# Order of the first tile's projections, of the weight conversions and of four steady stages in a hybrid encoder layer

**Trace summary.** One profiled execution on the slowest core, in us unless ns is written; L12 is line 12 of the kernel. 1 busy time (PEld: TensorE's weight loads), 2 busy tenths in 40 slices (PEclk: granted clock), 3 DMA queues, 4 the chain that ended last, 5 costly groups with the idle time before them and its releaser, 6 DMA issues.

```text
span 1839.3 us, 31979 instructions; the slowest of 8 cores (1833.2 to 1839.3 us)
## 1 busy us (share of the span) xinstructions
PE 1584.0 (86%) x11048; PEld 960.6 (52%) x11048; DVE 947.7 (52%) x1502; ACT 596.6 (32%) x937; POOL 489.1 (27%) x517
## 2 busy tenths in 40 slices
PE   5546469989999999989998899999998999987991
PEld 4323335567545664466545654566446654564470
DVE  1467116474475746475556637574647545573111
ACT  2334212342433442333323342334233333333101
POOL 2301005000560127001810154013700181016305
PEclk9868779999999999999999999999999999998996
DMA  9999994632557235633554355723562255323431
GB/s 195 196 124 147 125 173 128 177 75 67 172 167 187 62 120 174 200 84 96 173 185 113 86 158 167 186 67 115 172 195 81 94 170 162 121 73 125 155 111 46
DMA packets 68373, 249.40 MB, mean 136 GB/s; under 512 B 8310, under 2 KB 8566, under 8 KB 67484
## 3 DMA queue, kind: packets, MB, share of 16 engines
q1 hardware_dynamic: 55232, 196.86, 35.5%
q0 software_dynamic: 12688, 49.96, 16.3%
q10 hardware_dynamic: 300, 0.55, 0.1%
HBM read 257.49 MB, written 39.87 MB: 162 GB/s over the span
## 4 chain that ended last, share of the span: by engine, by line
PE 79%; DVE 10%; issue 5%; another core or an unknown queue 2%; POOL 2%; DMA 1%; ACT 1%; DVEq 0%; POOLq 0%; ACTq 0%
PE bank L801 33%; PE bank L830 14%; PE bank L630 10%; PE bank L771 6%; PE bank L620 3%; PE bank L780 1%; DVE sb_F L1111 1%; DVE sb_gn L1223 1%; DVE sb_l_st L1046 1%; DMA sb_hT<-x 1%; PE bank L599 1%; PE bank L690 1%; DVE sb_F L1187 1%; PE bank L642 1%
## 5 line engine op out<-in xcount | busy, mean ns | idle before, releaser
L801 PE MATMUL bank<-sb_hT,sb_slot 128*128 128x512 bf16 x2816 | 612.6, 380 | 10.6 <-DVE sb_hT L1254 10.6
L801 PEld LDWEIGHTS bank<-sb_hT,sb_slot 128*128 128x128 bf16 x2816 | 274.8, 98 | 341.9 <-issue 14.7
L830 PE MATMUL bank<-sb_slot,sb_act 128*128 128x256 bf16 x2816 | 334.3, 277 | 12.1 <-DVE sb_act L1274 10.2
L830 PEld LDWEIGHTS bank<-sb_slot,sb_act 128*128 128x128 bf16 x2816 | 275.8, 99 | 58.1 <-issue 19.3
L1274 DVE TENSOR_TENSOR sb_act<-sb_sgf,bank 128x512 bf16<-128x512 f32 x176 | 118.8, 684 | 284.9 <-PE bank L801 278.7
L1012 ACT ACTIVATE sb_sgf<-bank 128x512 f32<-128x512 f32 x176 | 105.1, 597 | 416.6 <-PE bank L801 384.3
L1111 DVE SCALAR_TENSOR_TENSOR sb_F<-sb_pre,sb_cf,sb_F 128x512 f32<-128x512 bf16 x192 | 226.7, 1184 | 18.7 <-ACT sb_F L919 5.3
L630 PE MATMUL bank<-sb_xT,sb_slot 128*128 128x512 bf16 x768 | 177.3, 386 | 13.0 <-DMA sb_slot<-wscr 13.0
L471 POOL TENSOR_TENSOR sb_hb<-sb_hb,sb_cf 128x1024 f32<-128x1024 f32 x64 | 159.5, 2492 | 6.5 <-ACT sb_hb L1023 5.9
L473 POOL TENSOR_TENSOR sb_hb<-sb_hb,sb_cf 128x1024 f32<-128x1024 f32 x64 | 157.2, 2456 | 9.5 <-POOL sb_hb L471 0.4
L524 POOL TENSOR_SCALAR sb_rms<-sb_rss 128x2 f32<-128x2 f32 x33 | 6.3, 191 | 566.3 <-ACT sb_gn L984 566.3
(11 more groups left out here) (209 smaller groups left out, 1763.6 us busy)
## 6 DMA issues: line engine op xcount, KB each, us to landing
sb_slot<-wscr SPq DMA_DIRECT2D x303, 512.0 KB, 4.4
sb_hb<-x SPq DMA_DIRECT2D x32, 512.0 KB, 9.0
y<-sb_hb POOLq DMA_DIRECT2D x32, 512.0 KB, 4.2
wscr<-wp POOLq DMA_DIRECT2D x30, 512.0 KB, 120.9
sb_slot<-wscr SPq DMA_DIRECT2D x32, 384.0 KB, 5.3
sb_hT<-x POOLq DMA_DIRECT2D x32, 256.0 KB, 9.0
sb_slot<-wp POOLq DMA_DIRECT2D x9, 512.0 KB, 21.0
wscr<-sb_slot SPq DMA_DIRECT2D x9, 512.0 KB, 11.9
```

Source lines behind the costliest of these rows:

```text
L801: m = e.matmul(pt, sl[:, kc, cols(jj)], hT[:, kc, :], start=kc == 0, stop=kc == 7)
L830: m = e.matmul(pt[:, 0:256], act_b[:, f, cols(b)], w_, start=f == 0, stop=f == 21)
```

**Timings so far.**

| what | value |
|---|---|
| time, median of 3 runs | 1840.68 us (1840.05 to 1841.87) |
| time of the profiled execution | 1840.35 us |
| its span | 1839.3 us |
| PE busy in the span | 1584.0 us (86%) |
| DVE, ACT, POOL busy | 947.7, 596.6, 489.1 us |
| PE busy, granted clock, DMA share, 0 to 46 us | 25.27 us, 1.00, 0.98 |
| the same, 92 to 138 us | 21.30 us, 0.61, 0.98 |
| the same, 184 to 230 us | 21.35 us, 0.74, 0.97 |
| the same, 230 to 276 us | 31.00 us, 0.77, 0.97 |
| the same, 276 to 322 us | 46.00 us, 1.00, 0.43 |
| the same, 540 to 1780 us (1240 us) | 1158.58 us, 0.99, 0.45 |
| first tile and sample on the chain of waits: projections on PE; convolution (L1111) on DVE | 27 to 72 us; 72 to 103 us |
| second tile's projections on the chain of waits | 194 to 281 us |

**Computes.**

```python
def token_mixers(x, conv_hist, ssm_state, win_k, win_v, ...):
    proj = jnp.einsum('bld,de->ble', x, w_in)
    z, xbc, dt_raw, q, k, v = jnp.split(proj, in_proj_split_points(), axis=-1)
    xbc_hist = jnp.concatenate([conv_hist.astype(xbc.dtype), xbc], axis=1)
    conv = conv_b
    for i in range(CONV_W):
        conv = conv + conv_w[i] * xbc_hist[:, i:i + seq]
    xbc = jax.nn.silu(conv)
    ...
    dt = jax.nn.softplus(dt_raw.astype(f32) + dt_bias.astype(f32))
    y, new_ssm = ssd_scan(xs, dt, a, bm, cm, ssm_state)
    y = gated_rms_norm((y + d_skip[:, None] * xs), z, ssm_norm_w)
    o = band_attention(q, k, v, slopes, attn_sinks)
    out = jnp.einsum('ble,ed->bld', jnp.concatenate([y, o], axis=-1), w_out)
    ...

def trunk_layer(x, ...):
    mix, ... = token_mixers(x, ...)
    h = layer_norm(DEEPNORM_ALPHA * x + mix, ln1_g, ln1_b)
    y = layer_norm(DEEPNORM_ALPHA * h + swiglu(h, w_gate, w_up, w_down), ln2_g, ln2_b)
```

**Patch.** In iteration 1 the convolution inputs (x) are projected first and the convolution follows each of them; k, v, dt, q and z come after, and the sample's initial state (ini) is transposed after dt. The first weight pieces are loaded in that order. POOL converts ten pieces, loads the first six pieces of tile 2 itself, converts twelve more, and issues the twelve down pieces at the stages gu of tile 1. The norm rows are loaded later. In a steady iteration the last x projection comes after the transposes of tile t-1, the first score stage (sc) comes before dta and dtb, the last down block comes after the transposes of tile t+1, and in fa the mask product cbm comes first, after which ACT may copy Btok.

```diff
+FIRST = (5, 6, 7, 8, 4, 2, 3, 0, 1)
...
+        def first_projections():
+
+            out = [("kvh", 1, 0), ("hal", 0, 0), ("hal", 1, 0)]
+            before_ = []
+            for i in range(4):
+                out += [("x", 0, i), ("x", 1, i)]
+                for u in (0, 1):
+                    for c in (2 * i, 2 * i + 1):
+                        out += [("cv", u, c)] + [("cs",) + p for p in before_]
+                        before_ = [(u, c)]
+            out += [("halo", 0, 0), ("halo", 1, 0)] + [("cs",) + p for p in before_]
+            for st, n in (("k", 1), ("v", 1), ("dt", 1), ("kvo", 1), ("q", 2), ("z", 2)):
...
+                if st == "dt":
+                    out.append(("ini", 0, 0))
+            return out
...
-            proj = projections(t) if t < NT else []
-            ORDER += interleave(proj, side, 1) if proj else side
+            proj = first_projections() if t == 1 else projections(t) if t < NT else []
+
+            ORDER += interleave(proj[:-1], side, 1) + proj[-1:] if proj else side
...
-                main = [("dta", t, 0), ("dtb", t, 0)] + sum(ms[:-1], [])
+                main = sum(ms[:-1], [])
+                first = main.pop([item[0] for item in main].index("sc"))
+                main = [first, ("dta", t, 0), ("dtb", t, 0)] + main
...
-                ORDER += interleave(queue, xts) if queue else xts
+                ORDER += interleave(queue[:-1], xts) + queue[-1:] if len(queue) > 1 else xts + queue
...
-            e.dma_start(out=cf[:, L1G:], in_=cf_d[:, L1G:]).then_inc(d_rows, 16)
-            for n in range(P_G, len(LOADS)):
+            for n in range(P_G + RING, len(LOADS)):
                 t, w = LOADS[n]
+                if (t, w) == (1, P_G + 4):
+                    e.dma_start(out=cf[:, L1G:], in_=cf_d[:, L1G:]).then_inc(d_rows, 16)
...
+            def load_again(n):
+
+                w, old = LOADS[n][1], LOADS[n - RING][1]
+                e.wait_ge(*used(1, old))
+                e.wait_ge(d_store[old], 16)
+                e.wait_ge(d_store[w], 16)
+                e.dma_start(out=slots[n % RING][:], in_=wscr_v[w]).then_inc(d_first[w], 16)
...
-                            for w in range(P_G, NPC):
+                            for w in range(P_G, P_G + 10):
                                 convert(w)
+                            for n in range(P_G, P_G + RING):
+                                load_again(n)
+                            for w in range(P_G + 10, P_D):
+                                convert(w)
+                elif st == "gu" and t == 1:
+                    for w in range(P_D + i, P_D + i + 1) if i < 10 else range(P_D + 10, NPC):
+                        convert(w)
...
                 elif st == "fa":
-                    e.wait_ge(*ev_part(("fa", t, i), 1))
+                    e.wait_ge(*ev_part(("fa", t, i), 2))
...
+                    e.tensor_tensor(out=cbm[par][:], in0=bank(k + 1)[:, 256:512].rearrange("p (g l) -> p g l", g=2),
+                                    in1=tri_f.unsqueeze(1).broadcast_to([128, 2, 128]),
+                                    op=ALU.mult).then_inc(EV[("fa", t, i)][0], 1)
...
-                    e.tensor_tensor(out=cbm[par][:], in0=bank(k + 1)[:, 256:512].rearrange("p (g l) -> p g l", g=2),
-                                    in1=tri_f.unsqueeze(1).broadcast_to([128, 2, 128]),
-                                    op=ALU.mult).then_inc(EV[("fa", t, i)][0], 1)
```

More of the change, by code:

```diff
@@ L238, in build @@
                   "dve_xdt", "dve_xdte", "dve_MT"))
-        dve_S, dve_F1, dve_g, dve_gn, dve_den, dve_l1, dve_l2, dve_so, dve_hts, dve_zs = map(sem, (
-            "dve_S", "dve_F1", "dve_g", "dve_gn", "dve_den", "dve_l1", "dve_l2", "dve_so", "dve_hts", "dve_zs"))
+        dve_S, dve_F1, dve_g, dve_gn, dve_den, dve_l1, dve_l2, dve_so, dve_hts, dve_zs, dve_ini = map(sem, (
+            "dve_S", "dve_F1", "dve_g", "dve_gn", "dve_den", "dve_l1", "dve_l2", "dve_so", "dve_hts", "dve_zs", "dve_ini"))
         pool_rms, pool_l1, pool_l2, pool_h, pool_y = map(sem, (
@@ L279, in projections @@
             out = [("kvh", t, 0)]
-            tiles = [0, 1] if t == 1 else [t]
-            for st, n in (("z", 2), ("q", 2), ("k", 1), ("v", 1), ("kvo", 1), ("hal", 1), ("x", 4)):
+            for st, n in (("z", 2), ("q", 2), ("k", 1), ("v", 1), ("dt", 1), ("kvo", 1), ("hal", 1), ("x", 4)):
+                if st != "kvo" or t == LAST:
+                    out += [(st, t, i) for i in range(n)]
+            return out
[10 more added lines that the diff above has]
+            for st, n in (("k", 1), ("v", 1), ("dt", 1), ("kvo", 1), ("q", 2), ("z", 2)):
                 for i in range(n):
-                    out += [(st, u, i) for u in tiles if st != "kvo" or u in (0, LAST)]
-                if st == "v":
-                    out.append(("dt", t, 0))
+                    out += [(st, u, i) for u in (0, 1) if (st, u) not in (("kvo", 1), ("dt", 0))]
+                if st == "dt":
+                    out.append(("ini", 0, 0))
             return out
@@ L289, in norm2 @@
             return [(t, b) for b in range(4)] + ([(0, 0)] if t == 1 else [])
-        ORDER = [("xb", 0, 0), ("xb", 1, 0), ("ini", 0, 0), ("xt", 0, 0)] + [("xt", 1, c) for c in range(4)]
+        ORDER = [("xb", 0, 0), ("xb", 1, 0), ("xt", 0, 0)] + [("xt", 1, c) for c in range(4)]
         left = []
@@ L303, in build @@
                 side += [("ha", t - 1, 0)]
-            proj = projections(t) if t < NT else []
-            ORDER += interleave(proj, side, 1) if proj else side
+            proj = first_projections() if t == 1 else projections(t) if t < NT else []
+            ORDER += interleave(proj[:-1], side, 1) + proj[-1:] if proj else side
             conv = []
-            for u in ([0, 1] if t == 1 else [t] if t < NT else []):
+            if 1 < t < NT:
                 for c in range(9):
-                    conv += [("cv", u, c)] if c < 8 else [("halo", u, 0)]
-                    conv += [("cs", u, c - 1)] if c else []
+                    conv += [("cv", t, c)] if c < 8 else [("halo", t, 0)]
+                    conv += [("cs", t, c - 1)] if c else []
             gu = [("gu", t - 1, i) for i in range(11)] if t > 1 else []
@@ L345, in build @@
         for it in range(1, NT + 1):
-            for t, ws in ((it, range(P_G)), (it - 1, range(P_G, NPC))):
+            for t, ws in ((it, range(P_G) if it > 1 else FIRST), (it - 1, range(P_G, NPC))):
                 if 1 <= t < NT:
@@ L350, in build @@
                         LOADS.append((t, w))
-                        slot_sum.append((slot_sum[n - RING] if n >= RING else 0) + 16 * (n >= P_G))
+                        slot_sum.append((slot_sum[n - RING] if n >= RING else 0) + 16 * (n >= P_G + RING))
         def group(w):
@@ L361, in piece_here @@
             n = load_no[(max(t, 1), w)]
-            if n < P_G:
-                e.wait_ge(d_first[w], 16)
+            if n < P_G + RING:
+                e.wait_ge(d_first[w], 16 if n < P_G else 32)
             else:
@@ L424, in store @@
                 piece_here(e, 1, w)
-                e.dma_start(out=wscr_v[w], in_=slots[w % RING][:]).then_inc(d_store[w], 16)
+                e.dma_start(out=wscr_v[w], in_=slots[slot_of(1, w)][:]).then_inc(d_store[w], 16)
             def load_x(t):
@@ L432, in load_x @@
                     e.dma_start(out=hb[t % 2][b][:], in_=x_d[r0:r0 + 128, :]).then_inc(d_x[b], 16)
-            for w in range(P_G):
+            for w in FIRST:
                 store(w)
@@ L493, in pool_program @@
                         e.dma_start(out=xb_s[0:64, :], in_=xs_d[:, :]).then_inc(d_xbs, 16)
-                        load_cast(0)
+                        load_cast(FIRST[0])
                     else:
@@ L500, in pool_program @@
                         if t == 1:
-                            for w in range(1, RING):
+                            for w in FIRST[1:RING]:
                                 load_cast(w)
                             e.dma_start(out=wdt[:].rearrange("p k c -> p (k c)"), in_=w_dt_d[:, :]).then_inc(d_wdt, 16)
-                            for w in range(RING, P_G):
+                            for w in FIRST[RING:]:
                                 load_cast(w)
@@ L603, in pe_program @@
                     e.wait_ge(d_cf, 16)
-                    pt = bank(two(("ini", 0), 2))
+                    pt = bank(two(("ini", 0), 2, True))
                     e.transpose(pt[:, 0:128], kvtok[:, 0:128], ident_f).then_inc(pe_ini, 1)
-                    pt = bank(two(("ini", 1), 2))
+                    pt = bank(two(("ini", 1), 2, True))
                     for c in range(4):
@@ L610, in pe_program @@
                 elif st == "z":
-                    if i == 0:
+                    if i == 0 and t > 1:
                         for c in range(nb):
@@ L624, in pe_program @@
                     w = (P_Q if st == "q" else P_X) + i
+                    if st == "x" and i == 0 and t < 2:
+                        for c in range(nb):
```

(18 more changed lines are left out.)

**Forecast.** Where the change acts first, waits for the decay and for weight pieces behind saturated DMA engines, not TensorE, were taken as the limit. Gains of 20 + 30 + 15 less 8 made 57 us, hence 1784 us, range 1758 to 1815 us.

**Effect.** New time over old: 0.9894, so faster.

The changed kernel took 1826.59 us (median of 5 executions, the lowest 1809.5 us, beside 1841.1 us before). The ratio is 0.9894, with a 95% interval of 0.9867 to 0.9921: faster by about 1.1%. The profiled execution took 1809.5 us against 1840.35 us, 30.9 us less. In three of the changed kernel's five executions two to four cores of one die had a granted clock of 0.941 to 0.946 and spans up to 1825.6 us, while the other cores needed 1801 to 1814 us; none of these was traced, so that the clock alone makes the 17 us between 1809.5 us and the median is not shown. The same file on another chip gave 1809.68 to 1813.16 us in four executions.

A forecast was written before the change was run, and what follows sets the result against it.

The forecast's parts named there:

- 20 us gained in the first tile: First tile: convolution inputs projected first, so 31 us of vector work run under the remaining projections; about 20 us saved.
- 30 in the second: Second tile's projections: reordered conversions and later norm rows bring weight pieces in time; 30 of 34.6 us of waits saved.
- 15 in the steady tiles: Steady tiles: hidden last hT eviction, early Btok copy and last down block behind the transposes together save 15 us.
- 8 given back: First tile's gate and up loads: twelve down conversions share the DMA engines with them, costing about 8 us.
- its way to a slower kernel: Twelve down conversions starve gate and up loads for 66 us, down weights come late: 1849 us; slower given 0.08.
- The forecast of 85 us: First tile: projections estimated to end near 85 us rather than 72, paced by vector work with its evictions.

**Why the prediction was wrong.**

It forecast 1784 us, within 1758 to 1815 us, from 20 us gained in the first tile, 30 in the second, 15 in the steady tiles and 8 given back: 57 us. The measured median was 1826.59 us, above the range. The profiled execution, 1809.5 us, lies inside its upper end, but it too gained 31 us and not 57. The direction was right. What follows accounts for these 31 us; the 17 us from there up to the median are not explained by it.

**Main cause.** The twelve down conversions, moved into the gate and up stage of the first tile, take back 34.4 of the 52.6 us won ahead of it. PE waits 26.6 us for gate and up pieces whose landing rose from 4.9 to 27.0 us, and the three portions behind these waits run 7.4 us longer at a lower granted clock. In a kernel that leaves the down conversions out, and so computes the down products with other weights, the waits vanish, the stage takes 85.5 instead of 119.8 us and the kernel takes 1778.5 us, 0.9675 of the time before.

**The step that failed** is the term for the twelve down conversions beside the gate and up loads, "about 8 us given back"; measured, 34.4 us. The prediction named this very mechanism as its way to a slower kernel, and put 66 us on it, but did not carry its weight into the sum. No row was set against the 8 us. Its own price would have served: twelve conversions at 5.5 us are 66 us of DMA work. The stage took 85.4 us before (281.0 to 366.4 us) at a DMA share of 0.52, with loads alone, which leaves 41 us free. That is an estimate from the kernel before alone, and the 25 us by which it falls short lie close to the 26.6 us that PE waited, closer than so rough a sum deserves. Twelve conversions issued in 6.12 us filled the share to 0.96 from 283 to 331 us. Moving the work does not make it less: with the same conversions issued earlier as one block there were 31.7 us of waits and 1815.7 us, and with four issued earlier and eight paced by PE's progress 21.1 us of waits and 1800.4 us.

**The first tile, 20 us forecast, 6.4 measured.** The convolution did come under the projections, and the wait for the decay in this tile went from 34.6 to 4.2 us. But the last projection ended at 96.8 us and not at 85 (71.7 us before). The convolution's inputs are projected in four rounds, each followed by its convolution. One round in the chain of waits of the changed kernel (start, us, what):

```profile
47.76 0.82 ACT sb_F L956
48.67 0.76 DVE sb_F L1148
49.53 0.76 DVE sb_F L1148
50.38 0.76 DVE sb_F L1148
52.16 3.12 PE bank L668 x8
55.43 0.55 issue
57.79 0.82 ACT sb_F L956
```

A round takes 10 us (47.76 to 57.79): ScalarE and VectorE empty the projection's banks in the same order in which they convolve, so PE, ahead of them, waits 10.9 us for a bank in these rounds and 4.5 us right behind them. After each such wait its matmuls are slower too (PE's timeline, eight behind a wait and eight without one):

```profile
52.16 3.11 PE L668 MATMUL bank<-sb_xT,sb_slot 128*128 128x512 bf16 x8 [3.24 <-ACT sb_act L935]
...
57.32 1.89 PE L668 MATMUL bank<-sb_xT,sb_slot 128*128 128x512 bf16 x8
...
101.92 0.62 PE L710 MATMUL bank<-sb_dtA,sb_cf 128*128 128x40 f32 x2 [4.25 <-DVE sb_dtA L1168]
```

The granted clock from 27 to 72 us was 0.85, where it had been 1.00. The vector work of the convolution was done at 73.4 us, and the projections of dt, q and z, which come behind it, then took PE from 74.7 to 96.8 us. The forecast of 85 us left 12 us for these 22. The last line is the decay sum: it needs only the dt product, which was done at 75.9 us, but stands behind q, z and the first scores in the order. No run places it earlier.

Even the 6.4 us are only kept because the supply was changed too. With the old supply of weights under the new order the kernel took 1825.4 to 1833.5 us, as much as with the steady stages alone (1826.2 to 1828.5 us).

**The second tile, 30 us forecast, 46.2 measured** (52.6 less 6.4). The mechanism was right: the 34.6 us of waits for pieces are gone. With the old supply under the new order the first gate and up product starts at 275.9 us, with the new supply at 228.4 us. The rest of the gain is the clock, which the prediction left out: PE's busy time in this part falls from 55.6 to 42.7 us for the same products, and its idle time from 34.9 to 1.6 us. Before, PE was granted 0.71 from 190 to 230 us and 0.80 from 230 to 281 us, between its stops; these are the stretches of the kernel after:

```profile
184.00:228.00 44.00, 42.37 (x320) 27.05 (x318) 13.26 (x23) 15.47 (x22) 1.06 (x3) 0.98 0.78 154
228.00:283.00 55.00, 55.00 (x443) 28.32 (x442) 36.24 (x36) 15.78 (x29) 32.36 (x22) 1.00 0.71 163
283.00:331.00 48.00, 21.44 (x143) 9.77 (x140) 8.45 (x14) 5.77 (x11) 0.00 (x0) 0.77 0.96 158
```

The last numbers of a row are the granted clock, the DMA share and GB/s. PE had 0.98 while it no longer stopped, and 0.77, so 1.2 GHz for a part of the time and 2.4 GHz for the rest, as soon as it stopped again. A stop costs more than its own length, here 7.4 us on 26.6 us.

**The steady tiles, 15 us forecast, 13 measured**: 1314.3 us from the first gate and up stage's end to the last one's start became 1301.3 us, and 1302.8 us with these stages alone moved (1305.0 us in a second trace of the changed kernel). The wait for the last eviction of hT fell by 7.7 of 9.1 us, the state products' by 3.1 of 11.6 us, about as forecast, and a new wait of 6.6 us at the decay sum came against them, which the forecast did not have.

The four measured terms, 6.4 + 46.2 + 13.0 - 34.4 = 31.2 us, are differences of one table of times, so they must add up to the 31.1 us between the two spans. Had only the price of the conversions been right, the forecast would have been 20 + 30 + 15 - 34.4 = 30.6 us. That this meets the 31.1 us is luck: the errors of the first two terms, -13.6 and +16.2 us, nearly cancel.

Why a load slows so much beside conversions is not settled by these runs. The Trainium skill, page "DMA: Bandwidth & Descriptors", section "Queues, rings and completion order", says that each DMA engine takes turns between its queues, a packet at a time. By that rule the loads on SP's queue and the conversions on POOL's share each engine. The trace agrees in direction (4.9 to 27.0 us for a load while both queues have work); no run here separates the turns from the conversions' own speed, as the size of their packets was not varied.

**What to carry to other kernels.**

When transfers are moved from a saturated stretch into one that looks half idle, add up the work of all queues up to each point where its data is needed, and compare that with the time left. If the sum does not fit, the stop moves with the transfers. A transfer written into a stage's place in the program is not paced by that stage unless its engine waits for something there. And before crediting work that is moved under another, ask what the next stage waits for: 6 of 20 forecast us came through in the first tile, and none of it without the change of supply.

**What the runs showed of the hardware.**

- Loads of 512 KB from HBM landed in 4.9 us (median) before twelve conversions were issued and in 27.0 us once these had been issued together on another queue; with the conversions left out they stayed at 5.0 us.
- Three stops of PE of 12.65, 7.98 and 5.93 us each made the next 32 matmuls take 9.91, 9.04 and 9.62 us instead of 7.07 us; the granted clock of the stretch was 0.77.
- Twelve conversions by DMA from fp32 to bf16 (eight write 512 KB each, four 384 KB) cost 31 to 33 us of the kernel's time as a burst (1809.5 and 1811.45 us with them, 1778.5 us without) and 22 us spread (1800.4 us).
